# Real and imaginary halves of a state space exchanged by transfers within SBUF, in place of products with a permutation matrix

### What is the reference?

```python
def ssm_branch(u, x0_re, x0_im, lam_re, lam_im, log_dt, b_re, b_im, c_re, c_im, d_skip, ...):
    lam = lax.complex(lam_re, lam_im)
    lam_bar = jnp.exp(lam * dt)
    bu = jnp.einsum('gpc,btgc->btgp', b_bar, ug)
    ...
    a = jnp.broadcast_to(lam_bar, bu.shape)
    def combine(e1, e2):
        a1, b1 = e1
        a2, b2 = e2
        return a2 * a1, a2 * b1 + b2
    _, xs = lax.associative_scan(combine, (a, bu), axis=1)
    y = jnp.einsum('gcp,btgp->btgc', c, xs).real.reshape(bsz, t, SSM_WIDTH) + d_skip * uf
    ...
```

### What was edited?

The permutation matrix and its 16 products are gone (one for the inputs and one for the states of each batch). In their place ScalarE issues two transfers of 64 partitions each, SBUF to SBUF, which write the exchanged halves to a new tile `other`; VectorE reads `other` from SBUF where it read PSUM.

```diff
@@ scalar engine @@
+            def swap_halves(src, signal):
+                for h in range(2):
+                    act.dma_start(other[(1 - h) * ST:(2 - h) * ST, :, :], src[h * ST:(h + 1) * ST, :, :]).then_inc(signal, 16)
+
+            def swap_inputs(b):
+                act.wait_ge(xin_copied, b + 1)
+                if b:
+                    act.wait_ge(x_ready, b)
+                else:
+                    act.wait_ge(acc_done, 2 * len(scores))
+                swap_halves(xin, xs_done)
+
+            def swap_states(b):
+                act.wait_ge(z_ready, b + 1)
+                swap_halves(z, zs_done)
...
                 if j == 0:
                     xin_copy(b)
+                    swap_inputs(b)
                     kt_copy(b)
+                if j == 3:
+                    swap_states(b)
@@ vector engine: states, unwind @@
-                dve.wait_ge(xs_done, b + 1)
-                tt(tb, ps[:, 3, :].rearrange("p (g k) -> p g k", g=GB), ts)
+                dve.wait_ge(xs_done, 32 * (b + 1))
+                tt(tb, other, ts)
...
-                dve.wait_ge(zs_done, b + 1)
-                tt(tb, ps[:, 2, :].rearrange("p (g k) -> p g k", g=GB), ts)
+                dve.wait_ge(zs_done, 32 * (b + 1))
+                tt(tb, other, ts)
@@ tensor engine @@
-                if (j, k) == (1, 1):
-                    swap_inputs(b)
...
-                if (j, k) == (3, 1):
-                    swap_states(b)
...
-            def swap_inputs(b):
-                pe.wait_ge(xin_copied, b + 1)
-                if b:
-                    pe.wait_ge(y_copied, b)
-                else:
-                    pe.wait_ge(sam_copied, 4)
-                pe.matmul(ps[:, 3, :], swap[:, :], xin[:, :, :], start=True, stop=True).then_inc(xs_done, 1)
-
-            def swap_states(b):
-                pe.wait_ge(z_ready, b + 1)
-                pe.matmul(ps[:, 2, :], swap[:, :], z[:, :, :], start=True, stop=True).then_inc(zs_done, 1)
```

More of the change, by code:

```diff
@@ L103, in __init__ @@
         sb = lambda n, s, d=F32: stack.enter_context(nc.sbuf_tensor("r_" + n, s, d, side="right"))
-        self.sgn, self.swap = sb("sgn", [P, 1]), sb("swap", [P, P])
+        self.sgn = sb("sgn", [P, 1])
         self.bb_x, self.bb_s, self.c_x, self.c_s = (
@@ L137, in load_small @@
         sp.dma_start(self.sgn[:, :], g.c_sign).then_inc(self.par_in, 16)
-        sp.dma_start(self.swap[:, :], g.c_swap).then_inc(self.par_in, 16)
         sp.dma_start(self.dsk[:, :], g.d_skip.rearrange("(g c) -> c g", c=GC),
@@ L158, in turn_lambda @@
         ps = g.ps
-        pe.wait_ge(self.par_in, 16 * 8)
+        pe.wait_ge(self.par_in, 16 * 7)
         for q in range(2):
@@ L215, in discretise @@
         dve.wait_ge(self.lam_copied, 1)
-        dve.wait_ge(self.par_in, 16 * 8)
+        dve.wait_ge(self.par_in, 16 * 7)
         exp_parts(self.dt[:, :], self.value(0), self.value(1), self.value(2), self.value(3))
@@ L312, in phase_mix @@
         bb_x, c_x, c_s, bb_s = par.bb_x, par.c_x, par.c_s, par.bb_s
-        pr, pi, qr, qi, wr, wi, rad, dsk, swap = par.pr, par.pi, par.qr, par.qi, par.wr, par.wi, par.rad, par.dsk, par.swap
+        pr, pi, qr, qi, wr, wi, rad, dsk = par.pr, par.pi, par.qr, par.qi, par.wr, par.wi, par.rad, par.dsk
         wst = sb("wst", [P, 2, KD, P])
@@ L321, in phase_mix @@
         kw_tok = sb("kw_tok", [P, 9, 68])
-        rel = sb("rel", [P, 2, NP])
+        relf = sb("rel", [P, 1572 + GB * NC])
+        rel = relf[:, 0:2 * NP].rearrange("p (s c) -> p s c", s=2)
         nci = g.nci
@@ L325, in phase_mix @@
         first_key = [sum((j + 1) * P for j in range(2, i)) for i in range(2, NT + 1)]
-        relf = rel[:, :, :].rearrange("p s c -> p (s c)")
-        hits = relf.bitcast(U8)
+        hits = relf[:, :].bitcast(U8)
         bits, neg, cand, put = (sb(n, [P, NK], I32) for n in ("bits", "neg", "cand", "put"))
@@ L356, in phase_mix @@
         mi, bst = carve(kTf, 2752, GB, P), carve(kTf, 3264, GB, P)
-        xall = carve(relf, 1056, GB, NC + 1)
+        xall, other = carve(relf, 1056, GB, NC + 1), carve(relf, 1572, GB, NC)
         gbuf, xin = carve(tokf, 0, T), carve(tokf, T, GB, P)
@@ L764, in xin_copy @@
                     act.wait_ge(z_ready, b)
-                    act.wait_ge(xs_done, b)
+                    act.wait_ge(xs_done, 32 * b)
                 else:
@@ L1242, in xin_products @@
                 pe.wait_ge(u_copied, b + 1)
+                if b:
+                    pe.wait_ge(xin_copied, b)
                 for q in range(GB):
@@ L1273, in y_products @@
                     pe.wait_ge(st_copied, 1)
+                    pe.wait_ge(sam_copied, 4)
+                else:
+                    pe.wait_ge(y_copied, b)
                 for q in range(GB):
@@ L3253, in __init__ @@
         self.c_sign = ins["c_sign"]
-        self.c_swap = ins["c_swap"]
         self.c_onehot = ins["c_onehot"]
@@ L3355, in shape_constants @@
         "c_sign": np.repeat(np.array([-1, 1], f), ST)[:, None].copy(),
-        "c_swap": np.roll(np.eye(P, dtype=f), ST, 0),
         "c_onehot": bucket(2 * P - 1 - np.arange(DIST)),
```

### What did one profiled run look like?

One profiled execution on the slowest core, in us unless ns is written; L12 is line 12 of the kernel. 1 busy time (PEld: TensorE's weight loads), 2 busy tenths in 40 slices (PEclk: granted clock), 3 DMA queues, 4 the chain that ended last, 5 costly groups with the idle time before them and its releaser, 6 DMA issues.

```text
span 2055.2 us, 36097 instructions
## 1 busy us (share of the span) xinstructions
PE 1961.2 (95%) x13731; PEld 1824.4 (89%) x13731; DVE 1486.4 (72%) x2584; ACT 793.5 (39%) x1286; POOL 316.7 (15%) x330
## 2 busy tenths in 40 slices
PE   5999999999978988999989999999999999999998
PEld 5959888899965677987889999999999999999998
DVE  5789988899747764427977777777777766666667
ACT  4243333332245651125644545454545431112123
POOL 0234333221234351130100000000000000000000
PEclk9999999999989999999999999999999999999999
DMA  6112222233230045422323232323232242432222
GB/s 159 47 42 82 79 69 82 77 98 110 73 109 28 2 136 182 135 102 104 103 63 88 66 88 65 91 63 91 63 92 61 72 144 104 137 110 93 85 97 83
DMA packets 186490, 183.72 MB, mean 89 GB/s; under 512 B 30618, under 2 KB 151866, under 8 KB 186242
## 3 DMA queue, kind: packets, MB, share of 16 engines
q1 hardware_dynamic: 185738, 180.12, 29.1%
q0 software_dynamic: 640, 2.10, 0.3%
HBM read 136.41 MB, written 44.86 MB: 88 GB/s over the span
## 4 chain that ended last, share of the span: by engine, by line
PE 44%; DVE 9%; ACT 3%; issue 3%; DVEq 0%; DMA 0%; SPq 0%; POOL 0%; ACTq 0%
PE ps L2983 22%; PE ps L59 21%; DVE f_acc L2760 2%; PE ps L3079 2%; DVE f_acc L2764 1%; ACT f_acc L2530 1%; ACT f_junk L2643 1%; DVE f_up L2775 1%; DVE f_z L2859 1%; DVE f_sums L2743 1%; DVE f_z L2863 1%; DVE f_sums L2741 1%; DVE f_wst L2746 1%; ACT f_up L2574 0%; DVE f_wl L2755 0%
## 5 line engine op out<-in xcount | busy, mean ns | idle before, releaser
L1101 PE MATMUL ps<-g_hT_h,j_wh 128*128 128x344 f32 (+1 forms) x840 | 286.5, 341 | 6.5 <-ACT g_qiT L741 4.0
L2983 PE MATMUL ps<-g_xT_h,f_wh 128*128 128x258 f32 x992 | 283.3, 286 | 3.8 <-DVE f_wl L2755 1.4
L2983 PE MATMUL ps<-g_xT_l,f_wh 128*128 128x258 f32 x992 | 280.1, 282 | 0.0
L2983 PE MATMUL ps<-g_xT_h,f_wl 128*128 128x258 f32 x992 | 279.5, 282 | 0.0
L1101 PE MATMUL ps<-g_hT_h,j_wl 128*128 128x344 f32 (+1 forms) x840 | 269.6, 321 | 0.0
L1101 PE MATMUL ps<-g_hT_l,j_wh 128*128 128x344 f32 (+1 forms) x840 | 269.6, 321 | 0.0
L59 PE MATMUL ps<-f_gh,f_dwh 128*128 128x344 f32 x768 | 245.8, 320 | 1.6 <-DVE f_fT L2898 1.6
L59 PE MATMUL ps<-f_gl,f_dwh 128*128 128x344 f32 x768 | 245.4, 319 | 0.0
L59 PE MATMUL ps<-f_gh,f_dwl 128*128 128x344 f32 x768 | 245.1, 319 | 0.0
L2900 DVE TENSOR_TENSOR f_fT<-ps,f_fT 128x1032 f32<-128x1032 f32 x119 | 146.6, 1232 | 123.2 <-PE ps L59 123.2
L2983 PE MATMUL ps<-f_th,f_wh 128*128 128x258 f32 x744 | 212.2, 285 | 7.7 <-ACT f_up L2569 7.0
(11 more groups left out here) (471 smaller groups left out, 4345.4 us busy)
## 6 DMA issues: line engine op xcount, KB each, us to landing
f_wst<-in_w_up SPq DMA_DIRECT2D x64, 512.0 KB, 5.8
j_wst<-in_w_in SPq DMA_DIRECT2D x34, 512.0 KB, 4.7
d_prod<-f_acc SPq DMA_DIRECT2D x32, 516.0 KB, 3.4
f_gst<-d_prod SPq DMA_DIRECT2D x32, 516.0 KB, 5.3
f_dwst<-in_w_down SPq DMA_DIRECT2D x32, 512.0 KB, 4.1
d_gates<-j_ring SPq DMA_DIRECT2D x16, 516.0 KB, 3.0
m_gt<-d_gates SPq DMA_DIRECT2D x15, 516.0 KB, 4.7
a_k<-in_cache_k SPq DMA_DIRECT2D x16, 256.0 KB, 2.8
```

What stands on the lines that cost most here:

```text
L1101: mm = pe.matmul(ps[0:n, t % 2, 0:CH], w[:, s, k, 0:n], x[:, k, c * CH:(c + 1) * CH], start=(k == 0 and q == 0), stop=(k == KD - 1 and q = ...
L2983: mm = pe.matmul(ps[:, b + c, 0:HB], w[:, o, ks], x_[:, k, :], start=(o in (0, 1, 5) and k == 0 and n == 0), stop=(k == 3 and n == 2), ski ...
```

### What were the times without the change?

| what | value |
|---|---|
| time, median of 3 runs | 2052.12 us (2052.01 to 2052.23) |
| the profiled execution's own time | 2057.11 us |
| its span | 2055.2 us |
| TensorE busy in the span | 95% |
| VectorE, ScalarE, GpSimd busy in the span | 72%, 39%, 15% |
| state-space stage, TensorE's first `xin_products` to the last batch's `y_products` | 156.24 to 420.45 us |
| TensorE busy from 160 to 434 us | 263.13 of 274 us |
| VectorE busy from 160 to 434 us | 249.36 of 274 us |

### What happened to the run time?

The edit hardly moved the run time (+0.24%).

The changed kernel takes 2059.65 us (median of 20 runs, 2054.97 to 2067.41), the kernel before 2054.94 us in the same number of runs (2052.01 to 2063.22). The ratio is 1.0024, 95% interval 1.0016 to 1.0033: slower by about a quarter of a per cent, where 2047 us had been forecast against 2052.

What follows compares the result with a forecast made beforehand. TensorE and VectorE, both nearly full, wait for each other in the state-space stage; 6 us from the earlier inputs' exchange, less 1 to 2 us of stretched products, ends it about 5 us earlier: 2047 us, range 2039 to 2053.

Steps and rivals of the forecast that it cites:

- What bounds the stage: State-space stage: TensorE already waits 10.6 us for VectorE's states, so most of the products' 14 us turns into longer waits.
- The inputs' exchange: First exchange of each batch: ready some 3 us after the inputs, VectorE's wait falls about 1.2 us in five batches, 6 us.
- the second exchange has a search round to hide behind: States' exchange in each batch: its transfers land during a VectorE search round; no time was put on it.
- A term that was too small: VectorE's products in the stage that now read SBUF for PSUM may be stretched at times, costing 1 to 2 us in sum.
- The other side of the forecast: Transfers land as late as 5.1 us, 1.6 us later than the product in five batches: 2060 us; slower had chance 0.12.

### Why was the prediction wrong?

**What bounds the stage: right.** The prediction said that TensorE already waits for VectorE at the output products, so that most of the 14 us of freed products would turn into longer waits. They did: those waits went from 10.6 to 24.0 us. With no exchange at all, by neither products nor transfers, the kernel still took 2057.44 us, 1.0008 of the kernel before (0.9999 to 1.0017). Without VectorE's 18 search rounds in the stage, the kernel before fell to 2041.05 us; without them and without any exchange the kernel took 2025.29 us: only then do the products' 14 us, and a little more, come off.

**The inputs' exchange: right by itself, with some luck.** An earlier exchange of the inputs was to gain 6 us, less 1 to 2 us by which VectorE's products would be stretched. With the inputs alone exchanged by transfers and the states by the product as before, the kernel took 2050.89 us, ratio 0.9977 (0.9967 to 0.9987): 4.7 us gained. There the exchanged inputs were of use 3.8, 2.9 and 2.9 us after the inputs in the three batches that waited, for 4.2 us by the product and an estimate of 3. In the changed kernel's trace it was 4.4 and 4.3 us in the two that waited, and the waits fell from 8.4 to 3.9 us, by 4.5 in place of 6. The estimate leaned on two transfers that landed in 2.3 and 5.1 us, read as a quieter and a fuller queue. But they were 4 and 32 KB of one burst, in which the landing falls step by step with the size (32 KB 5.1, 24 KB 4.0, 16 KB 3.1, 8 KB 2.3 us), so they show no such thing. That the 128 KB of the inputs then landed in 2.3 us too was luck.

**The step that failed: "the second exchange has a search round to hide behind".** The states' exchange was priced at nothing, and its product's removal at nothing gained or lost. It is the main cause of the outcome: with it the ratio goes from 0.9977 to 1.0024, which is 0.47% or 9.7 us (good to some 3 us), twice the gain of the inputs. In the changed kernel's own trace VectorE waits 3.5 us for the states' transfers, where it was to wait for none. With those transfers issued earlier, the loss can be taken apart further:

- About 4.5 us (good to some 3.5) come back with a product in the old place. The states' product stood on TensorE shortly before the output products, and without it TensorE waits longer and its granted clock is lower: 0.983 on average over the changed kernel's 20 runs, 0.987 in the kernel before. With the states' transfers issued early the kernel took 2061.59 us (1.0020, 1.0007 to 1.0034); with an added product for each batch in the old place, whose result nobody reads, 2054.41 us (0.9998, 0.9987 to 1.0009) and a mean clock of 0.987. The traces show the way. Between the output products and the next batch's input products TensorE needs 11.36 us at 2.4 GHz; behind waits of 2.9 to 4.3 us in the trace without the unread product, with a granted clock of 0.78 to 0.87, so part of it at the lower level of 1.2 GHz, it took 12.7 to 14.0. After each even batch VectorE waits there for just these inputs, so the delay is on the path: 6.4 us in the four even batches (12.74, 12.82, 12.99 and 13.32 us), none in the trace with the product. VectorE's waits for the inputs are 7.5 and 2.2 us in the two. But VectorE's own work is also 3.5 us shorter in the second, so the clock is not the only thing that the product changed.
- About 4 us (good to some 3) are left: 2054.41 us (0.9998) with the states' transfers issued early and the unread product, against 2050.89 us (0.9977) with the product itself as the exchange, where TensorE does the same work. It is not shown what they are. The transfers alone they can hardly be: with the unread product and no exchange at all, so no transfers, the kernel was as far behind (2055.83 us, 1.0004). What these two share is that VectorE reads the exchanged states from SBUF and not from PSUM, and its same 504 instructions of the stage took 239.5 and 240.7 us in their traces, against 236.6. That is one trace each, so it is argued and not shown.

The late issue, which the trace shows plainly (0.7 to 5.4 us behind the scan's end, since ScalarE first rounds weights that it waits for), was not the cause by itself: with the issue moved ahead, VectorE's waits for the states' transfers fell from 3.5 to 1.7 us and the kernel was no faster. But it matters for the remedy: when both products were kept unread beside the late transfers, the mean clock was back at 0.986, yet those waits grew to 10.3 us and the time to 2064.56 us.

**What stays open.** The same unread product added to the kernel without any exchange gave only 1.6 us (2057.44 to 2055.83 us), with overlapping intervals. So the part of the clock is shown where the states go by early transfers, and not as a fixed price of a missing product. The profiled executions of the kernel before and of the changed one (2057.11 and 2057.38 us) have about the same delay in the even batches, 2.9 and 3.2 us; that the changed kernel loses by its clock rests on the mean over its runs. The kernels without the states' product also scatter more (2051 to 2062 us with no exchange, 2049 to 2055 with the inputs' transfers alone), and part of that may be where VectorE's work falls against GpSimd's; no run tests it.

**A term that was too small.** VectorE's products that now read SBUF were to be stretched by 1 to 2 us. The 16 of them took 938 ns at the mean against 691 from PSUM, 16 x 0.247 = 4.0 us in sum. The others came out nearly even in sum, so VectorE's same 504 instructions of the stage took 237.90 us in place of 234.34. VectorE sets the stage, so these 3.6 us count in full: with 3.5 us of waits for the states' transfers, and 4.7 us less waiting for the inputs and their exchange, they make up the 2.4 us by which VectorE's part of the stage grew in the trace.

The other side of the forecast named slow landing (5.1 us) and 2060 us. That time was met by luck, for the reason was not: in the changed kernel the transfers land in 2.3 and 2.6 us at the median.

### What carries over to other kernels?

Work taken from an engine that waits for another at a fixed point comes back as waiting at that point; whether it is worth anything is seen by relieving the other engine alone and looking again, and here two limits stood behind each other. Compare an engine's load over the same instructions, not over a fixed window, which a slower kernel fills with less work. Split a change that does the same thing in two places: one half of this one gained 4.7 us and the other lost 9.7. When TensorE's waits grow, read its granted clock after them, and ask who waits for the products that then run slowly.

### What did the hardware show that was not expected?

**Useless work made a kernel faster.** Eight unread products, some 7 us of TensorE time, made the kernel with early transfers 4.5 us faster by the ratios to the kernel before (7.2 us by the medians), with the mean granted clock up from 0.983 to 0.987. In the kernel without any exchange the same products gave 1.6 us, which is within the noise. The fall of the clock is not a sure thing: in the changed kernel's trace a wait of 3.15 us was followed by slow products (12.98 us to the next inputs, granted clock 0.87), one of 3.05 us was not (11.37 us, 1.00). The Trainium skill, "TensorE: Matmul & The Clock Gate", section "Part 1: The HAM clock gate", says that the array's clock has two states, 1.2 and 2.4 GHz, and goes by how busy the array has been; these traces agree in that the slow products stand behind waits.

**A tiny VectorE instruction can take as long as GpSimd's.** Two rows of the changed kernel's timeline, and the same instruction by itself 20 us later:

```profile
206.11 2.37 POOL L599 TENSOR_TENSOR j_wl<-j_wst,j_wh 128x1024 fp32r<-128x1024 f32 x1 [6.43 <-ACT j_wh L683]
206.15 2.36 DVE L960 TENSOR_SCALAR j_put<-j_count 128x6 int32<-128x6 f32 x1
...
226.09 0.17 DVE L960 TENSOR_SCALAR j_put<-j_count 128x6 int32<-128x6 f32 x1
```

Six elements on each partition take 0.17 us, and 2.36 us while GpSimd subtracts two SBUF arrays; the two end within 0.03 us of each other. The Trainium skill, "SBUF — State Buffer", section "SBUF: two separate sides", calls the ports that the two engines share an exclusive lock, behind which the other engine fully blocks; these rows agree. The products that read PSUM were never stretched: all 16 in the kernel before took 0.69 us, while those that read SBUF took up to 1.80.

**The same transfer lands in 2.3 or in 5.3 us.** 128 KB within SBUF landed in 2.3 us at the median for the inputs, and in 5.3 for the states of the kernel without search rounds, in whose batch 3 they were issued 1.4 us behind a 512 KB load; issued ahead of the rounding in the kernel with its search rounds they landed in 3.3. ScalarE also spends 0.47 to 0.87 us on each issue in the changed kernel.
